# A decoder layer: 32x32 HGRN levels, earlier value rows, halves of one expert's loads, another order of the last steps

### What is the reference?

```
def step(s, inp):                      # HGRN2, per chunk; s is the state of a head
    qc, gc, kc, vc = inp               # gc = log forget gate
    gcs = jnp.cumsum(gc, axis=1)
    decay = jnp.exp(jnp.where(causal, gcs[:, :, None] - gcs[:, None, :], -jnp.inf))
    attn = jnp.einsum('bihk,bjhk,bijhk->bhij', qc, kc, decay)
    o_inter = jnp.einsum('blhk,bhkv->blhv', qc * jnp.exp(gcs), s)
    o_intra = jnp.einsum('bhij,bjhv->bihv', attn, vc)
    ...
hg = jnp.einsum('nd,edf->nef', t, w_gate)      # experts
hu = jnp.einsum('nd,edf->nef', t, w_up)
act = jax.nn.silu(hg) * hu * gates[..., None]
moe = jnp.einsum('nef,efd->nd', act, w_down)
...
x = x + gate * (p[i] @ W['w_ple_proj'][i])
y = rmsnorm(x, W['final_norm_w'])
```

### What was edited?

Four things. (1) The blocks of the lower levels have 32 tokens instead of 64: six lower levels (the diagonal among them) of both 128-token halves share one bank and are masked and summed at once into a strip, which is then spread on the four diagonal blocks. The levels of 32 and 64 tokens are extra matmuls that are copied. (2) The rows of values for the decode are turned between the decay differences, copied and sent through DRAM there, and the tree's part of a head runs ahead of the state updates. (3) The gate and up weights of the fourth expert (index 3) are loaded in halves, the first of them once half of the first expert's product is done; the down weights of experts 4 to 6 are issued behind the gate and up weights of the same expert. (4) Half of the output transposes run ahead of the last norm, the last square is made on the vector engine, the square root's table is asked for early, and one scaling goes from the scalar to the vector engine.

```diff
-BLK = P // 2
-NL = 7
+BLK = P // 4
+NL = 6
...

+def sample_values():
+    for half in range(2):
+        ps = open_a("vs", half)
+        for j in range(4):
+            last = nc.tensor.transpose(ps[0:NS, j * P:(j + 1) * P], PR[:, P_V + 4 * half + j, NP_:T], ident)
+        last.then_inc(a_full, 1)
 for q in range(H // 4):
     diff(q)
+    if q == 2:
+        sample_values()
...
+eng.wait_ge(a_took, ja["vs", 1] + 1)
+eng.dma_start(v_rows, vss).then_inc(vs_out, 16)
+eng.wait_ge(vs_out, 16)
+vb_load(0)
 eng.wait_ge(a_took, ja["st", 1] + 1)
 eng.dma_start(outs[2]..., stage).then_inc(st_out, 16)
-eng.wait_ge(a_took, ja["vs", 1] + 1)
-eng.dma_start(v_rows, vss).then_inc(vs_out, 16)
-eng.wait_ge(vs_out, 16)
-for b in range(2):
-    vb_load(b)
+eng.wait_ge(v_took, jv["y", KT - 1] + 1)
+vb_load(1)
...
 def levels(h):
+    ps = open_v("lv", h)
     for tt in range(2):
-        ps = open_v("lv", h, tt)
-        blocks = [slice(tt * P + BLK * i, tt * P + BLK * i + BLK) for i in range(2)]
+        blocks = [slice(tt * P + BLK * r, tt * P + BLK * r + BLK) for r in range(4)]
         for a in range(NL):
-            for i, tk in enumerate(blocks):
+            c = BLK * (NL * tt + a)
+            for r, tk in enumerate(blocks):
...
-                mm(ps[BLK * i:BLK * i + BLK, BLK * a:BLK * a + BLK], x, y, start=True, stop=True)
-        mm(ps[0:BLK, BLK * NL:BLK * NL + BLK], qk[:, hl, NL - 1, blocks[0]], qk[:, hl, NL - 1, blocks[1]],
-           start=True, stop=True).then_inc(v_full, 1)
+                mm(ps[BLK * r:BLK * r + BLK, c:c + BLK], x, y, start=True, stop=True)
+    for tt in range(2):
+        c = BLK * (2 * NL + tt)
+        for i in range(2):
+            k0 = tt * P + 2 * BLK * i
+            last = mm(ps[2 * BLK * i:2 * BLK * i + 2 * BLK, c:c + BLK], qk[:, hl, 5, k0:k0 + 2 * BLK],
+                      qk[:, hl, 5, k0 + BLK:k0 + 2 * BLK], start=True, stop=True)
+    last.then_inc(v_full, 1)
     ps = open_v("off", h)
-    mm(ps[:, 0:P], qk[:, hl, 7, 0:P], qk[:, hl, 7, P:NP_], start=True, stop=True).then_inc(v_full, 1)
+    mm(ps[:, 0:P], qk[:, hl, 7, 0:P], qk[:, hl, 7, P:NP_], start=True, stop=True)
+    for tt in range(2):
+        last = mm(ps[:, P + 64 * tt:P + 64 * tt + 64], qk[:, hl, 6, tt * P:tt * P + P],
+                  qk[:, hl, 6, tt * P + 64:tt * P + P], start=True, stop=True)
+    last.then_inc(v_full, 1)
...
 # vector engine, per head
-    for i in range(2):
-        mask(h, i)
+    mask(h)
     if h >= 2:
         eng.wait_ge(a_full, ja["o", h - 2] + 1)
-    for i in range(2):
-        level_sum(h, i)
-    for i in range(2):
-        first_block(h, i)
-    for i in range(2):
-        between(h, i)
-    nc.vector.tensor_copy(AT[:, h % 2, P:2 * P], full("off", h)[:, 0:P]).then_inc(v_took, 1)
+    level_sum(h)
+    on_diagonal(h)
+    fifth_level(h)
+    last_levels(h)
     if h:
         take_decoded(h - 1)
+    if h < HH - 2:
+        tree(h // 2 + 1, 4 * (h % 2), 4 * (h % 2) + 4)
     eng.wait_ge(s2_in[h % 2], 16 * (h // 2 + 1))
     for k in range(HH):
         ...                                     # eight state updates
-    if h < HH - 2:
-        tree(h // 2 + 1, 4 * (h % 2), 4 * (h % 2) + 4)
+def level_sum(h):
+    eng.wait_ge(lv_masked, h + 1)
+    nc.vector.tensor_reduce(strip[:, h % 2], LVt[:, h % 2].rearrange("p t a c -> p t c a"), AX.X, ALU.add
+                            ).then_inc(at_sum, 1)
+def on_diagonal(h):
+    eng.wait_ge(at_sum, h + 1)
+    tt(own_blocks(h).rearrange("p t (b c) -> p t b c", b=4), strip[:, h % 2]..., K[:, K_BM:K_BM + P]...
+       ).then_inc(at_spread, 1)
...
 # loads of the experts
 def next_expert(t):
+    if t == SLOTS:
+        eng.wait_ge(gu_half, 1)
+        load_halves(t, 0, [ahead_in, ahead_in])
+        eng.wait_ge(main.gu_full, 1)
+        load_halves(t, 1, [main.wg[0], main.wu[0]])
+        return
     eng.wait_ge(main.gu_full, t - SLOTS + 1)
     load_gate(t)
     load_up(t)
+    if t <= SLOTS + 3:
+        next_down(t)
+    if t < SLOTS + 3:
+        return
     if t == E - 1:
         load_pairs()
     if t + 1 < E and t + 1 != CHECK:
         next_down(t + 1)
...
 # the end, tensor engine
-norm_sum(3, sq_end[:, 0])
-for half in range(2):
-    out_row(open_a("out", 0, half), 0, half).then_inc(a_full, 1)
+out_row(open_a("out", 0, 0), 0, 0)
+out_row(open_v("out", 1, 0), 1, 0)
+out_row(open_a("out", 2, 0), 2, 0)
+norm_sum(3, sq_end[:, 0], 2)
 ps = open_v("sd")
 eng.wait_ge(a_took, ja["norm", 3] + 1)
-turn_factors(ps, 0).then_inc(v_full, 1)
-for half in range(2):
-    out_row(open_v("out", 1, half), 1, half).then_inc(v_full, 1)
-for half in range(2):
-    out_row(open_a("out", 2, half), 2, half).then_inc(a_full, 1)
+turn_factors(ps, 0).then_inc(v_full, 2)
+out_row(open_a("out", 0, 1), 0, 1).then_inc(a_full, 2)
+out_row(open_v("out", 1, 1), 1, 1).then_inc(v_full, 1)
+out_row(open_v("out", 2, 1), 2, 1).then_inc(v_full, 1)
...
 # the end, vector engine
+    if c == KT - 1:
+        tt(sq_end[:, c], xT[:, c], xT[:, c]).then_inc(sq_done, 1)
     ts(fT[:, c], xT[:, c], col(R_FIN + c), ALU.mult).then_inc(norm_done, 1)
-for c in range(KT + 1):
-    if c < KT:
-        gate_in(c)
-    if c:
-        add_ple(c - 1)
-    if c >= 3:
-        add_square(c - 2, 3, sq_end)
+for c in range(KT):
+    gate_in(c)
+    if c >= 2:
+        add_square(c - 1, 3, sq_end)
+    add_ple(c)
...
+ts(ostage[0:NS, 2, 512:1024], full("out", 2, 1)[0:NS, :], rtok[0:NS, 1, 2:3], ALU.mult).then_inc(v_took, 1)
```

More of the change, by code:

```diff
@@ L62 @@
 Y_NORM_AT = 6
-BLK = P // 2
-NL = 7
+BLK = P // 4
+NL = 6
+K_BM = 640 + NL * BLK
 TAB0 = 4
@@ L96, in constants @@
     c[:, K_LM + (NL - 1) * BLK:K_LM + NL * BLK] = r == q
+    c[:, K_BM:K_BM + P] = row // BLK == col // BLK
     c[:, K_W4:K_W4 + 4] = [4, 3, 2, 1]
@@ L181, in make_jobs @@
             a.add("diff", q, part)
+        if q == 2:
+            for half in range(2):
+                a.add("vs", half)
     for i in range(2):
@@ L187, in make_jobs @@
             a.add("vtok", tt, half)
-    for half in range(2):
-        a.add("vs", half)
     for h in range(HH):
-        for tt in range(2):
-            v.add("lv", h, tt)
+        v.add("lv", h)
         v.add("off", h)
@@ L228, in make_jobs @@
         for half in range(2):
-            (v if tt == 1 else a).add("out", tt, half)
+            (v if tt == 1 or (tt == 2 and half) else a).add("out", tt, half)
     return a, v
@@ L329, in build @@
         QK.append(carve(2, 8, NP_, at=temp))
-        LVt = carve(2, NL, BLK)
+        LVt = carve(2, 2, NL, BLK)
+        strip = carve(2, 2, BLK)
         AT = carve(2, 384)
@@ L340, in build @@
         stage_h = carve(HH, DV, at=early)
-        vb = carve(2, HH * DV)
-        assert used[0] <= early + CT * T
-        vss = stage_h[0:NS, :, :].rearrange("p a b -> p (a b)")
+        vb = [carve(HH * DV, at=early + KT * T), carve(HH * DV, at=early + HH * DV)]
+        assert (KT + 4) * T <= CT * T and KT * T + HH * DV <= CT * T
+        vss = AM[0:NS, 0, 0:8].rearrange("p a b -> p (a b)")
         KK = sq
@@ L493, in build @@
         qk_ready, kl_ready = sem("qk_ready"), sem("kl_ready")
-        lv_masked, at_sum, at_moved = sem("lv_masked"), sem("at_sum"), sem("at_moved")
+        lv_masked, at_sum, at_spread, at_moved = sem("lv_masked"), sem("at_sum"), sem("at_spread"), sem("at_moved")
         qz_ready = sem("qz_ready")
@@ L513, in build @@
         ld_pg, ld_pp, x_new = sem("ld_pg"), sem("ld_pp"), sem("x_new")
+        gu_half, ahead_in = sem("gu_half"), sem("ahead_in")
         rtok_ready, gs_out = sem("rtok_ready"), sem("gs_out")
@@ L630, in next_down, with load_halves @@
                 load_down(t)
-            def next_expert(t):
+            def load_halves(t, h, landed):
+                for j, name in enumerate(("w_exp_gate", "w_exp_up")):
+                    eng.dma_start(GU[t % SLOTS][:, j, 2048 * h:2048 * h + 2048],
+                                  ins[name][0, t].rearrange("(p k) c -> p (k c)", p=P)[:, 2048 * h:2048 * h + 2048]
+                                  ).then_inc(landed[j], 16)
+            def next_expert(t):
+                if t == SLOTS:
[4 more added lines that the diff above has]
+                    return
                 eng.wait_ge(main.gu_full, t - SLOTS + 1)
@@ L664, in _ @@
             for tt, (t0, n) in enumerate(TOK):
-                if tt == 1:
+                if tt != 1:
+                    eng.wait_ge(a_took, ja["out", tt, 1 if tt == 0 else 0] + 1)
+                if tt:
                     eng.wait_ge(v_took, jv["out", tt, 1] + 1)
-                else:
-                    eng.wait_ge(a_took, ja["out", tt, 1] + 1)
                 dst = outs[0][0, t0:t0 + n] if tt < 2 else outs[1][:, 0]
@@ L731, in vb_load @@
             def vb_load(b):
-                eng.dma_start(vb[:, b % 2], v_rows[b:b + 1].to_broadcast([P, HH * DV])).then_inc(vb_in[b % 2], 16)
+                eng.dma_start(vb[b % 2], v_rows[b:b + 1].to_broadcast([P, HH * DV])).then_inc(vb_in[b % 2], 16)
```

(67 more changed lines are left out.)

### What does the profiler show before the change?

The page is one execution under the profiler, slowest core; times in us unless marked ns, Lnnn a source line. Parts: engine busy times, 40 slices in busy tenths (PEclk is TensorE's granted clock), DMA queues, the critical chain, the costliest instruction groups (busy, mean ns, idle before and its releaser), DMA issues.

```text
span 662.9 us, 8899 instructions
## 1 busy us (share of the span) xinstructions
PE 604.2 (91%) x3418; PEld 400.1 (60%) x3418; DVE 298.1 (45%) x959; ACT 176.0 (27%) x422; POOL 80.8 (12%) x101
## 2 busy tenths in 40 slices
PE   4999999999997899799999799999898987899995
PEld 2888888778585778688877343333333322344784
DVE  2588379568549899752311740100000101025663
ACT  3122328611635133536100411111011100100323
POOL 4200023320012111100000121121111111000000
PEclk9999899999999899999999899999898987999997
DMA  9834356997325656717999598999999999998001
GB/s 276 262 128 140 116 195 206 360 344 237 127 99 168 200 170 195 236 52 261 363 397 405 203 355 337 424 424 424 426 425 422 425 420 423 427 407 296 1 1 65
DMA packets 45413, 179.64 MB, mean 271 GB/s; under 512 B 3899, under 2 KB 12543, under 8 KB 37168
## 3 DMA queue, kind: packets, MB, share of 16 engines
q1 hardware_dynamic: 34848, 147.21, 56.9%
q0 software_dynamic: 10000, 30.67, 14.5%
q10 hardware_dynamic: 520, 1.15, 0.5%
HBM read 167.65 MB, written 17.39 MB: 279 GB/s over the span
## 4 chain that ended last, share of the span: by engine, by line
PE 66%; DMA 21%; DVE 8%; issue 2%; ACT 1%; SPq 1%; ACTq 0%; DVEq 0%
PE bank L897 21%; DMA arena<-in_w_exp_up 15%; PE bank L1341 11%; PE bank L1136 9%; PE bank L1377 5%; DVE arena L1803 5%; DMA arena<-in_w_in 5%; PE bank L1475 4%; PE bank L1050 2%; DVE arena L1811 2%; DVE arena L2064 1%; PE bank L1350 1%; PE bank L994 1%; PE bank L1200 1%; PE bank L1004 1%
## 5 line engine op out<-in xcount | busy, mean ns | idle before, releaser
L897 PE MATMUL bank<-hT,arena 128*128 128x264 f32 x768 | 176.9, 390 | 1.6 <-DMA arena<-in_w_in 0.9
L897 PEld LDWEIGHTS bank<-hT,arena 128*128 128x128 f32 x768 | 145.7, 192 | 27.9 <-ACT arena L1581 2.5
L1341 PE MATMUL bank<-arena,hT 128*64 128x512 f32 x512 | 121.4, 623 | 19.0 <-DMA arena<-in_w_exp_up 13.5
L1341 PEld LDWEIGHTS bank<-arena,hT 128*64 128x64 f32 x512 | 39.7, 143 | 92.0 <-issue 90.4
L1811 DVE SCALAR_TENSOR_TENSOR hT<-hT,sq,bank 128x256 f32<-128x256 f32 x16 | 7.7, 480 | 138.1 <-ACT hT L1725 138.1
L1803 DVE TENSOR_TENSOR arena<-arena 128x256 f32<-128x256 f32 (+7 forms) x146 | 60.3, 457 | 16.5 <-ACT arena L1618 9.2
L1377 PE MATMUL bank<-arena,sq 128*64 128x512 f32 x256 | 58.5, 599 | 0.9 <-ACT sq L1730 0.9
L1136 PE MATMUL bank<-arena 128*128 128x264 f32 x256 | 58.1, 387 | 1.1 <-issue 1.1
L1136 PEld LDWEIGHTS bank<-arena 128*128 128x128 f32 x256 | 48.4, 190 | 10.1 <-issue 2.1
L1548 ACT ACTIVATE arena<-bank 128x264 f32<-128x264 f32 x40 | 15.5, 389 | 111.9 <-PE bank L897 111.8
L1725 ACT ACTIVATE hT<-bank 128x256 f32<-128x256 f32 x16 | 6.1, 383 | 143.0 <-PE bank L1341 143.0
(11 more groups left out here) (310 smaller groups left out, 671.9 us busy)
## 6 DMA issues: line engine op xcount, KB each, us to landing
arena<-in_w_exp_gate SPq DMA_DIRECT2D x16, 2048.0 KB, 25.1
arena<-in_w_exp_up SPq DMA_DIRECT2D x16, 2048.0 KB, 29.5
arena<-in_w_exp_down SPq DMA_DIRECT2D x16, 2048.0 KB, 20.9
arena<-in_w_in SPq DMA_DIRECT2D x13, 2048.0 KB, 10.2
out<-arena POOLq DMA_DIRECT2D x18, 512.0 KB, 5.6
arena<-in_w_out SPq DMA_DIRECT2D x4, 2048.0 KB, 11.2
arena<-in_state_ssm POOLq DMA_DIRECT2D x8, 512.0 KB, 8.1
arena<-in_state_hgrn POOLq DMA_DIRECT2D x8, 512.0 KB, 5.9
```

The source lines that it names most:

```text
L897: last = mm(ps[:, 0:T], w[:, k, j * P:(j + 1) * P], x, start=(k == 0), stop=(k == KT - 1))
L1341: last = mm(bank[p][r, :].rearrange("p (w f) -> p w f", w=2), xgT[:, p, k % 4, CAP * (k // 4):CAP * (k // 4) + CAP], gu[:, :, k, FF // 2 * ...
```

### What were the times without the change?

| | |
|---|---|
| median of 3 runs | 667.54 us (665.11 to 671.46) |
| profiled execution, its span | 664.68 us, 662.9 us |
| tensor engine busy | 604.2 us (91%) |
| vector engine busy | 298.1 us (45%) |
| scalar engine busy | 176.0 us (27%) |
| read from HBM, written | 167.65 MB, 17.39 MB |
| chain that ended last | PE 66%, DMA 21%, DVE 8%, issue 2% |

### What happened to the run time?

Run time went down by 2.5%.

The changed kernel takes 651.81 us (median of 4, 647.26 to 654.54) against 668.61 us before (median of 4, the three of the page and one more): ratio 0.975, 95% interval 0.971 to 0.979. Its profiled execution took 647.26 us, with a span of 645.5 us, so the spans differ by 17.4 us.

| stage, us | before | after | difference |
|---|---|---|---|
| start to the first decay difference | 164.6 | 164.3 | -0.3 |
| decay differences and HGRN heads | 136.3 | 124.1 | -12.1 |
| output projection, routing | 82.8 | 82.8 | 0.0 |
| experts | 235.9 | 234.6 | -1.3 |
| gate product | 29.1 | 29.1 | 0.0 |

The account below looks back on a forecast made before the run. Vector and tensor engine wait in turn in the heads, with the tensor engine setting the pace afterwards; experts are a weight stream. Head -9, experts -3, end -4: -16 us on 667.5, some held back, gives 652.5 us; range 643 to 661.

Parts of the forecast that it names:

- the head stage: HGRN heads: waits between vector and tensor engine returned, less 4 us for more small matmuls; -9 us.
- Value rows: Head stage, first sample: making the value rows early takes away the vector engine's 3.7 us wait, which lies on the path.
- Small levels: Level matmuls of each head: 48 of 32 columns for 24 of 64 cost an estimated 0.5 us a head, 4 us.
- strongest way to the slow side: Head stage: 32-column matmuls cost 3.2 us a head more, 26 us against 20 gained, time 674 us; slower given 0.04.
- Waits given back: Head stage: all 11.5 us of the level matmuls' wait returned, plus 1.5 us of the value rows' wait.
- Loads: Expert stage: a hole in the weight stream loses 3.5 us of transfer; 3 us expected back.
- End: Kernel end: half the transposes ahead of the norm, one scaling to the vector engine, last square directly behind its sum; -4 us.

### Why the prediction came out near the measured time

It said 652.5 us and 651.8 us were measured, but the terms did not all fall where it put them. By the traces the head stage gave 12.1 us where 9 were forecast, the expert stage 1.3 where 3 were, and the end 3.7 where 4 were. That the sum came so near is partly luck: inside the head stage, too much gain from waits and a loss from small matmuls that was a gain went opposite ways.

**The main cause.** The kernel is faster because the tree of running products, which the next head's levels need, now runs ahead of the eight state updates, which the tensor engine needs only later, in its decode. Done alone on the kernel before, this move shortened the head stage from 136.3 to 126.3 us and the whole kernel to a ratio of 0.982. The level matmuls had stood idle 11.5 us for the vector engine; with the move alone they stood 1.8 us.

**Value rows.** The prediction gave part of the gain to sending the value rows early, since the first updates had waited 3.7 us for them. This step missed. With the rows sent late again and the tree ahead, the first updates did not wait and the stage took 123.8 us, no more than the 124.1 us of the full change: the tree's first part, over 5 us, covers the travel. Early rows pay where the tree is behind the updates. With that order and the small levels the stage takes 129.0 us with early rows and 137.7 with late ones; 3.8 us of this difference are slow clock. What early rows would have given alone, on the kernel before, was not run.

**Small levels.** The prediction feared 0.5 us a head more for 48 matmuls of 32 columns in place of 24 of 64, and named as its strongest way to the slow side that they cost 3.2 us more. Its count took in the diagonal only on the new side; like for like it is 48 for 28. This step missed in its sign. From the start of the levels to the decode the tensor engine takes 2.12 us, before 2.49. Putting the old levels back cost 2.4 us in the stage (after taking off 1.7 us of half clock). The kernel before with the tree moved alone, which has old levels and late rows, and the changed kernel with late rows differ by 2.5 us. On the vector engine the gain was larger than forecast, as two sums over 448 columns a head became one over 384, 14.0 us to 6.6; but with the old levels put back the tensor engine stood idle only 0.4 us longer, so that saving was hidden.

**Waits given back.** All of the 11.5 us and 1.5 us more were counted as returned. That was too much. In fact 0.7 us of that wait stays, and the tensor engine now waits 2.4 us for the state updates in front of the decode and 1.0 us for the scalar engine's squares ahead of the norm. A wait of 0.7 us ahead of the value rows' transposes went. The whole stage, before and after (length, then the busy time of the tensor engine, with its granted clock third from the end):

```profile
164.60:300.85 136.25, 123.47 (x1122) 98.01 (x1120) 100.97 (x282) 55.60 (x146) 18.37 (x24) 0.97 0.49 153
```

```profile
164.33:288.46 124.13, 119.50 (x1505) 94.17 (x1503) 93.42 (x264) 55.58 (x146) 18.40 (x24) 1.00 0.53 169
```

So 8.1 us of idle time came back net, and 4.0 us of busy time. Of the latter 2.5 us are the small levels. The other 1.5 us are slow clock, which the prediction did not have: the kernel with the tree moved alone runs the matmuls of before in 122.0 us at a granted clock of 1.00. In the kernel before, from the third head's levels to the next projection tile, behind the longest wait, 4.80 us went by at a granted clock of 0.58, where the seventh head needed 3.05 us to its next product.

**Loads.** The mechanism was right: the stretch at 176 GB/s in a weight stream that later runs at 424 closed, and the last weights land 3.0 to 5.0 us sooner after the stage's start. In the profiled pair 2.95 us of it arrived, and 1.7 us went again, because the product behind that landing ran at a granted clock of 0.80 and took 8.78 us instead of 7.09. That is no cost of the change: the same product took 7.09, 9.30 and 9.84 us in three traces with the old loads and 8.53 to 9.76 us in five with the new. Over the traces, the expert stage is 237.8 us with the old loads (mean of three) and 234.0 us with the new (mean of five), 3.8 us. No run parts the early halves from the new order of the down weights.

**End.** -4 us were forecast. From the last gate product to the end of the kernel 14.3 us went by before and 10.6 after, and 13.8 in the changed kernel with the old loads and the old end, so the new order is worth 3.2 to 3.7 us. Its parts were not run one by one. The scaling of the rows ends 5.0 us sooner behind that product (6.6 us for 11.6), but from there to the end of the span 4.0 us pass, where the old order took 2.7 us in one trace and 3.7 in another.

### What carries over to other kernels?

Where two engines hand work to each other, sort each engine's list by when the other one needs the result: two lines moved here gave 9.9 us of the head stage by themselves, four times the 2.5 us of rewriting the small products. Parts that remove the same wait don't add up, so each must be tried alone and taken out alone before one of them gets the credit. When a stage streams at its full rate from some point on, look for the last hole ahead of that point, since its bytes are time at the end.

### What did the runs show of the hardware?

The same code in the same place takes longer in one run than in another when the tensor engine's clock falls behind a wait. Behind decode matmuls that waited for the vector engine, a projection tile of sixteen matmul records took 3.76 us at a granted clock of 1.00 in one trace, and 5.44 us in another, where the stretch shows 0.68, a mix of the two levels, 2.4 and 1.2 GHz:

```profile
202.60:206.30 3.70, 3.70 (x18) 3.13 (x19) 3.57 (x11) 0.00 (x0) 1.36 (x2) 1.00 0.60 151
```

```profile
204.00:209.40 5.40, 5.40 (x21) 4.32 (x18) 5.23 (x17) 0.00 (x0) 1.43 (x2) 0.68 0.66 183
```

Such drops add up to 3.4 us in one head stage and 6.3 us in another, so a difference of a few us between two traces is read only after the stretches' clocks are compared.

Small matmuls that write to four different quarters of the partitions start very close together. The 96 records of a head's levels, two for each of 48 matmuls, start in the 0.96 us between 222.87 and 223.83 us, 10 ns apiece and 20 ns for a matmul:

```profile
222.87 0.53 PE L1077 MATMUL bank<-arena 128*32 128x32 f32 x38
...
223.83 0.42 PE L1082 MATMUL bank<-arena 128*64 128x32 f32 x8
```

Of the 64-column form, which writes to two halves of the partitions, 60 records took 2.07 us, 34.5 ns apiece and 69 ns for a matmul. The Trainium skill, "TensorE: Matmul & The Clock Gate", section "Wait — 56ns, not 53.3ns?", gives a floor of about 25 ns from start to start, however small a matmul is; these matmuls go below it, and the measurement decides. The same page's section "Why this matters for your kernels" has matmuls with few output rows run side by side when their outputs start at different multiples of 32 partitions; the trace is in line with that, with 640 records of 198 ns each in 7.7 us of busy time, though the ends of records are modelled by the profile.
